# A hybrid attention layer on eight cores: one 128-row block a core becomes two 64-row chunks a core, and the sparse head group works on the rows of x instead of on projected keys and values

## The chip, the cores and the metric

One Trainium2 chip, a program on all 8 cores of it. The time is the device time of the slowest core, in microseconds (us). There is no traffic between the cores: each computes 128 of the 1024 output rows from the whole input.

## The reference, cut to what matters

One layer over x (1024 rows, 2048 columns). With hn = RMSNorm(x), one projection gives everything: `proj = hn @ w_in`, split into A (16 query heads of 64, 2 key and value heads), B (4 heads of 128: bq, bk, bv), the indexer (iq, ik, iw), C (cq) and the gate.

```
A: query chunk c (64 rows) attends to chunks c-2..c, with a bias table and a learned sink
B: isc = sum_h iw_h * relu(iq_h . ik / 8); keys of chunks > the query's own are barred
   idx = top 256 of isc;  logits = bq . bk[idx] / sqrt(128) + bias;  out = softmax(logits) @ bv[idx]
C: softmax(cq . mk / sqrt(128)) @ mv over 256 memory rows, mk and mv = RMSNorm(mem) @ w_mem
h = x + (concat(A, B, C) * silu(gate)) @ w_out;   out = RMSNorm(h)
```

A query in chunk c may see only chunks 0 to c. For B, `bq . bk[t]` is `bq . (hn[t] @ W_k)`, which is also `(W_k @ bq) . hn[t]`, and `p @ (hn @ W_v)` is `(p @ hn) @ W_v`.

## The kernel before, in words

Core c owns the 128-row block c. Its input holds the 8 blocks of x rotated, so that its own block is the last (`OWN`), the one before it is `PREV`, and the rest are all the others, barred by a mask where they lie in the future.

**Splitting.** Every large product is done in three matmuls of rounded fp32 (`three`): high part by high part, high by low, low by high. ScalarE makes the high part of each weight tile (`high`, a copy into `w_hi`), VectorE the low part (`low`, raw minus high into `w_lo`), and GpSimd takes the low part of the tiles for which `by_pool` holds (the ticks beside which VectorE runs a round of the top-k choice). Weight tiles are split up to 3 ticks before use, in rings of four (`NW`), and loaded by the SP queue into raw places, of which there are 4 plus some that are lent for a time. SP issues each load after a wait for the low part of the tile that had the place before.

**The ticks.** A hand-written table of ticks `T_...` sets the order on all engines; a tick is one weight tile.
1. 16 ticks, `keys`: tile k of x is loaded, scaled, split into `hn_hi` and `hn_lo`, squared and added up for the norm, and B's keys of all 1024 rows are built: 4 heads by two banks by three matmuls of 512 columns, 24 a tick.
2. The indexer's queries, its keys, the keys and values of A for two blocks (`T_IQ` to `T_3A`), the four score products, and the norm's chain. Before it, eight banks are copied into `bkT`. That place first held the bias lines VA and VB; so the copies wait for `va_stored` and `vb_stored`.
3. 80 ticks from `T_3A`: steps of five ticks, four with six matmuls (`own_pair`: queries and gate of the own rows) and one with twelve (`values`: B's values of four blocks). Beside them VectorE runs the 32 rounds of the choice: a maximum of eight over 1024 scores (`dve.max`) and their removal (`match_replace`), two rounds a step.
4. 16 ticks `values` for the other four blocks with A's attention beside them; 32 ticks for C's keys and values with B's attention beside them: for each of the 4 heads a 128 x 1024 logit tile, a softmax, 8 transposes and 8 fp32 matmuls with `bv`.
5. 32 ticks of the output product, the residual, the final norm, four stores.

The bias tables of A and B are laid out in DRAM by two copies from DRAM to DRAM (`ta_dram`, `tb_dram`), issued on the SP queue at the end of the first 16 ticks, and read back later.

## Time and profile before

| | us |
|---|---|
| median of 3 runs | 502.42 |
| lowest and highest | 499.23, 536.37 |
| the profiled execution, own time | 497.98 |
| its span (core 0, the slowest) | 496.0 |
| TensorE busy | 448.7 (90%) |
| VectorE busy | 356.8 (72%) |
| ScalarE busy | 271.2 (55%) |
| GpSimd busy | 100.2 (20%) |
| bytes moved by DMA | 100.66 MB, mean 203 GB/s |

The span runs from the first to the last instruction; the execution's own time is 2 us more. PE is TensorE's matmuls, PEld its weight loads, DVE VectorE, ACT ScalarE, POOL GpSimd, SPq the queue from which SP issues transfers. The matmul durations in a row overlap (each is followed by the next before it has drained), so the time that one costs is the distance between the starts of two neighbours.

### The profile page before, as it was taken

To read this page: it belongs to the slowest core of one execution; us is meant where nothing else is said; L and a number is where in the kernel's file an instruction comes from. 1 tells how busy PE (TensorE), PEld (TensorE's weight loads), DVE (VectorE), ACT (ScalarE), POOL (GpSimd) and SP (SyncE) were. 2 spreads that over 40 slices of the span, in tenths; PEclk is the share of its full clock that TensorE was granted. 3 is DMA by queue.
4 is the path that set the end of the run, shared out by engine and by line. 5 is a ranking of instruction groups with operands and counts; after the bars stand their busy time and mean duration, and the time that the engine had idled before them with its cause. 6 is when DMAs were issued, how large, how long until landed. Compare 5 with 4: busy or idle time off the path is not lost.

```text
span 496.0 us, 6257 instructions; the slowest of 8 cores (484.5 to 496.0 us)
## 1 busy us (share of the span) xinstructions
PE 448.7 (90%) x2218; PEld 374.5 (75%) x2218; DVE 356.8 (72%) x654; ACT 271.2 (55%) x406; POOL 100.2 (20%) x50
## 2 busy tenths in 40 slices
PE   7999999806999999999999996979999989999992
PEld 6887788606887777878888775758889988888871
DVE  3674585006425999999999989997786555579893
ACT  5754673005425655666657573635865344477881
POOL 0000000000530354656565543340000000000000
PEclk9999999955999999999999998999999999999997
DMA  6766577454314688998889859635427464989922
GB/s 192 226 210 201 178 234 139 127 146 136 107 44 170 208 252 288 293 316 296 297 244 306 283 190 300 204 96 176 133 63 246 124 185 118 309 269 305 321 99 85
DMA packets 38499, 100.66 MB, mean 203 GB/s; under 512 B 4400, under 2 KB 8512, under 8 KB 38468
## 3 DMA queue, kind: packets, MB, share of 16 engines
q1 hardware_dynamic: 37748, 98.15, 63.6%
q10 hardware_dynamic: 720, 2.11, 1.5%
q8 instruction: 17, 0.28, 0.2%
q14 instruction: 14, 0.11, 0.1%
HBM read 99.16 MB, written 5.29 MB: 211 GB/s over the span
## 4 chain that ended last, share of the span: by engine, by line
PE 42%; DVE 22%; DMA 15%; issue 8%; ACT 7%; SPq 4%; POOL 1%; ACTq 0%; DVEq 0%; POOLq 0%
PE bank L1259 11%; PE bank L1263 11%; PE bank L1261 11%; DVE w_lo L947 8%; DMA w_raw<-w_stream 6%; ACT w_hi L662 4%; DMA w_raw_own<-w_stream 4%; SPq L508 3%; DVE xsq_sum L954 3%; PE bank L1292 3%; DMA xn_raw<-mem_rows 3%; DMA x_raw<-x_turned 2%; DVE W L1046 2%; DVE etmp L1214 2%; PE bank L1367 2%
## 5 line engine op out<-in xcount | busy, mean ns | idle before, releaser
L662 ACT ACTIVATE w_hi<-w_raw 128x512 fp32r<-128x512 f32 (+2 forms) x141 | 112.0, 799 | 76.2 <-PE bank L1263 43.7
L947 DVE TENSOR_TENSOR w_lo<-w_raw,w_hi 128x512 fp32r<-128x512 f32 (+2 forms) x119 | 105.6, 898 | 46.5 <-ACT w_hi L662 46.1
L1259 PE MATMUL bank<-w_hi,hn_hi 128*128 128x512 f32 (+2 forms) x304 | 108.2, 390 | 21.4 <-ACT bkT L737 18.6
L1263 PE MATMUL bank<-w_hi,hn_lo 128*128 128x512 f32 (+2 forms) x304 | 104.4, 378 | 0.0
L1261 PE MATMUL bank<-w_lo,hn_hi 128*128 128x512 f32 (+2 forms) x304 | 104.3, 377 | 0.0
L1259 PEld LDWEIGHTS bank<-w_hi,hn_hi 128*128 128x128 f32 x304 | 58.0, 193 | 34.9 <-ACT bkT L737 19.0
L1261 PEld LDWEIGHTS bank<-w_lo,hn_hi 128*128 128x128 f32 x304 | 58.7, 193 | 11.0 <-issue 1.0
L1263 PEld LDWEIGHTS bank<-w_hi,hn_lo 128*128 128x128 f32 x304 | 58.5, 192 | 10.4
L612 POOL TENSOR_TENSOR w_lo<-w_raw,w_hi 128x1024 fp32r<-128x1024 f32 (+1 forms) x22 | 51.9, 2361 | 60.5 <-ACT w_hi L662 43.3
L1259 PE MATMUL bank<-hn_hi,w_hi 128*128 128x512 f32 x128 | 40.5, 392 | 3.4 <-DVE w_lo L947 3.4
L1261 PE MATMUL bank<-hn_lo,w_hi 128*128 128x512 f32 x128 | 40.1, 390 | 0.0
L1263 PE MATMUL bank<-hn_hi,w_lo 128*128 128x512 f32 x128 | 40.1, 389 | 0.0
L1043 DVE MAX8 top<-W 128x8 f32<-128x1024 f32 x32 | 39.0, 1218 | 0.0
L1046 DVE MATCH_REPLACE8 W<-top,W 128x1024 f32<-128x1024 f32 x32 | 38.7, 1209 | 0.0
L624 POOL TENSOR_TENSOR bkT<-bkT,rstd_b 128x1024 f32<-128x1024 f32 x4 | 9.4, 2393 | 128.4 <-ACT rstd_b L743 128.4
L662 ACT ACTIVATE w_hi<-w_raw_idx 128x1024 fp32r<-128x1024 f32 (+2 forms) x12 | 9.8, 814 | 40.8 <-DMA w_raw_idx<-w_stream 35.1
L1259 PEld LDWEIGHTS bank<-hn_hi,w_hi 128*128 128x128 f32 x128 | 23.9, 188 | 9.2 <-DVE w_lo L947 4.4
L947 DVE TENSOR_TENSOR w_lo<-w_raw_idx,w_hi 128x520 fp32r<-128x520 f32 (+2 forms) x9 | 7.3, 817 | 32.5 <-ACT w_hi L662 32.4
L1263 PEld LDWEIGHTS bank<-hn_hi,w_lo 128*128 128x128 f32 x128 | 24.0, 188 | 5.0
L1261 PEld LDWEIGHTS bank<-hn_lo,w_hi 128*128 128x128 f32 x128 | 24.0, 188 | 5.0
L1259 PE MATMUL bank<-w_hi,yT_hi 128*128 128x512 f32 x64 | 25.5, 399 | 0.2 <-DVE w_lo L947 0.2
L1263 PE MATMUL bank<-w_hi,yT_lo 128*128 128x512 f32 x64 | 25.0, 391 | 0.0
(194 smaller groups left out, 767.2 us busy)
## 6 DMA issues: line engine op xcount, KB each, us to landing
w_raw<-w_stream SPq DMA_DIRECT2D x57, 512.0 KB, 5.5
w_raw<-w_stream SPq DMA_DIRECT2D x81, 256.0 KB, 4.6
x_raw<-x_turned SPq DMA_DIRECT2D x15, 512.0 KB, 5.4
w_raw_own<-w_stream SPq DMA_DIRECT2D x14, 512.0 KB, 5.8
w_raw_out<-w_stream SPq DMA_DIRECT2D x12, 512.0 KB, 5.9
w_raw_early<-w_stream SPq DMA_DIRECT2D x9, 512.0 KB, 4.5
w_raw_idx<-w_stream SPq DMA_DIRECT2D x5, 512.0 KB, 6.4
xn_raw<-mem_rows ACTq DMA_DIRECT2D x4, 512.0 KB, 5.1
```

The source lines that it names most:

```text
L508: sp.dma_start(raw_of(n, 0, w), src).then_inc(s.w_loaded[RAW_AT[n]], 16)
L612: pool.tensor_tensor(w_lo[:, n % NW, 0:w], raw_of(n, 0, w), w_hi[:, n % NW, 0:w].bitcast(F32), ALU.subtract)\
L662: act.activation(w_hi[:, n % NW, 0:w], raw, ACT.Copy).then_inc(s.w_high, 1)
L947: dve.tensor_tensor(dst, raw, hi.bitcast(F32), ALU.subtract).then_inc(s.w_low_dve, 1)
L954: dve.tensor_tensor(xsq_sum[:, :], xsq_sum[:, :], xsq[:, k % 2, :], ALU.add).then_inc(s.xsq_added, 1)
L1043: dve.max(top8[:, :], W[:, :]).then_inc(s.top_max, 1)
L1046: dve.match_replace(W[:, :], top8[:, :], W[:, :], TAKEN).then_inc(s.top_out, 1)
L1214: dve.reciprocal(e, e).then_inc(s.gate_rec, 1)
L1259: pe.matmul(d, hi, r, start=start, stop=False)
L1261: pe.matmul(d, hi, r, start=False, stop=False)
L1263: last = pe.matmul(d, lo, r, start=False, stop=stop)
L1292: last = pe.matmul(bank[6 + f], w, t[:, f, k, :], start=k == 0 and part == 0, stop=k == KT - 1 and part == 1)
```

## The change

- **Rows.** Core c owns chunks c and 15 - c (64 rows each), so every core has the same number of visible chunks. Of the eight key blocks, five (`FIXED`) are used by the high chunk alone on all cores, block 0 by both, and three (`FREE`) serve the low or the high chunk by the core. Which, is a table of three offsets (0 or 256) that TensorE reads into registers; the matmuls of the three free blocks take 256 of 512 columns of an operand (or of a bank) at that offset.
- **B's logits.** For each of the 16 tiles of the model dimension, `turn_queries` ("q") multiplies the tile of the key weights into the queries (4 fp32 matmuls of 128 columns, unsplit weights), and `sparse_logits` ("S") adds to nine slots of logits: block 0 with 512 columns, seven blocks with 256, three matmuls each. B's keys are never built.
- **B's values.** After the softmax, `chosen_rows` ("U") multiplies the transposed probabilities with the rows of x, in 16 tiles of 128 x 1024 from a new input, and `sparse_values` ("V") multiplies the result with the value weights (8 fp32 matmuls a pair of tiles). B's values are never built.
- **Streamed keys.** `hn_hi` and `hn_lo` are a ring of 12 tiles. The own rows and the two chunks ahead of each come as a small input (`xw`, 384 columns).
- **Order.** One list, `PLAN`: 16 Q (indexer queries, A's keys and values, B's queries), 16 IK (the indexer's keys) mixed with the first 5 q and 4 S, then 4 of each with the four score products, then 8 groups of six O (own rows) and one S with q, then 8 O, 16 pairs of memory keys and values (MK, MV) with A's attention beside, 16 T (output rows of A) with C's attention and B's softmax beside, 8 times two U and one V with T between, and the rest of T.
- **Smaller parts.** There are 6 raw places in one ring. The gate's silu is a tanh and one product, the factor 0.5 being in the row scale. A's two sides are kept apart by operands with zeros in the other half (three products of 256 columns where one of 512 stood). The bias lines come from one matmul with a one-hot input; `ta_dram` has 64 rows a head where it had 128, and `tb_dram` is built in five pieces, of 4 heads by 64 rows each.

VectorE in the stage of the choice. Before, two rounds of the choice and the low parts of one step and a half (`top` is the eight maxima, `W` the scores, `w_lo` the low part of a weight tile, `w_raw...` the raw places):

```order
L1043 MAX top_124<-W 128x8
L916 MEMSET pace 128x1
L1046 MATCH_REPLACE W<-top_124,W 128x1024
L947 TENSOR_TENSOR w_lo<-w_raw,w_hi 128x1024
L916 MEMSET pace 128x1
L1043 MAX top_124<-W 128x8
L916 MEMSET pace 128x1
L1046 MATCH_REPLACE W<-top_124,W 128x1024
L947 TENSOR_TENSOR w_lo<-w_raw_idx,w_hi 128x1024
L947 TENSOR_TENSOR w_lo<-w_raw,w_hi 128x512
```

Now, one round, a low part, the low part of the turned queries (`q_lo`), the next round:

```order
L1076 MAX top_142<-W 128x8
L1001 MEMSET pace 128x1
L1079 MATCH_REPLACE W<-top_142,W 128x1024
L1037 TENSOR_TENSOR w_lo<-w_raw,w_hi 128x1024
L1089 TENSOR_TENSOR q_lo<-bank,q_hi 128x512
L1001 MEMSET pace 128x1
L1076 MAX top_142<-W 128x8
L1001 MEMSET pace 128x1
L1079 MATCH_REPLACE W<-top_142,W 128x1024
```

There are 4 rounds, 3 low parts and one `q_lo` in one of the eight groups; GpSimd has the other 3 low parts.

TensorE, late in the program, where the probabilities (`PTB`) meet the rows of x: the end of a tile U, with the registers' offsets, the V of the pair before (8 fp32 matmuls on raw weights) and the start of an output tile:

```order
L1369 MATMUL bank<-PTB_hi,w_hi 128x256
L1371 MATMUL bank<-PTB_lo,w_hi 128x256
L1373 MATMUL bank<-PTB_hi,w_lo 128x256
L1528 MATMUL bank<-w_raw,UT 128x128 x8
L1369 MATMUL bank<-w_hi,yT_hi 128x512
L1371 MATMUL bank<-w_lo,yT_hi 128x512
L1373 MATMUL bank<-w_hi,yT_lo 128x512
```

Nothing like it stood there before; B's values were built with 512 columns a matmul from tile to tile. The SP queue, where the table of B is laid out. Before (behind the last tile of x), and now (amid the weight tiles of the O stage):

```order
L540 DMA ta_dram<-va_dram 2048x1x256
L543 DMA tb_dram<-vb_dram 512x1x1024
L508 DMA w_raw_idx<-w_stream 128x520 x2
L508 DMA w_raw<-w_stream 128x520 x4
```

```order
L603 DMA ta_dram<-line_dram 1024x1x256
L563 DMA w_raw<-w_stream 128x1024
L563 DMA w_raw<-w_stream 128x512
L563 DMA w_raw<-w_stream 128x1024 x3
L608 DMA tb_dram<-line_dram 256x1x128
L608 DMA tb_dram<-line_dram 256x1x640
L608 DMA tb_dram<-line_dram 256x1x128 x3
L563 DMA w_raw<-w_stream 128x1024 x3
```

The core of the diff:

```diff
-def light(n):
-    s, i = divmod(n - T_3A, STEP)
-    return None if i == 0 else divmod(4 * s + i - 1, KT)
...
+def plan():
+    out = [("Q", k) for k in range(KT)]
+    early = 0
+    for k in range(KT):
+        out.append(("IK", k))
+        if k == 2:
+            out.append(("q", 0))
+        if k % 3 == 0 and k > 0 and early < S_EARLY:
+            out += [("q", early + 1), ("S", early)]
+            early += 1
+    for k in range(S_EARLY, S_INDEX):
+        out += [("q", k + 1), ("S", k)]
+    for k in range(S_INDEX, KT):
+        out += [("O", GROUP * (k - S_INDEX) + i) for i in range(GROUP)]
+        out += ([("q", k + 1)] if k + 1 < KT else []) + [("S", k)]
+    out += [("O", i) for i in range(GROUP * (KT - S_INDEX), OWN_TILES)]
+    for k in range(KT):
+        out += [("MK", k), ("MV", k)]
+    out += [("T", i) for i in range(len(T_A))]
+    n = len(T_A)
+    for p in range(8):
+        out += [("U", 2 * p), ("U", 2 * p + 1)]
+        if p > 0:
+            out.append(("V", p - 1))
+        if p < T_BETWEEN:
+            out.append(("T", n))
+            n += 1
+    out += [("T", n), ("V", 7)] + [("T", i) for i in range(n + 1, len(T_ORDER))]
+    return out
...
-            def values(n, half, k):
-                for t in range(4):
-                    cols = slice(P * t, P * t + P)
...
-                    last = three([bank[t]], hn_hi[:, half, k, cols], hn_lo[:, half, k, cols],
-                                 [w_hi[:, n % NW, 0:512]], [w_lo[:, n % NW, 0:512]], k == 0, k == KT - 1)
...
+            def turn_queries(t, k):
...
+                dst = bank[5].rearrange("p (s h q) -> p s h q", s=2, h=BH)
+                for h in range(BH):
+                    last = pe.matmul(dst[:, :, h, :], raw_of(t, P * h, P * h + P), bqT[:, h, :], start=True, stop=True)
+                return last
...
+            def sparse_logits(k, offsets):
...
+                for place in range(NB):
+                    slot = place + 1
+                    dst = bank[slot // 2][:, 256 * (slot % 2):256 * (slot % 2) + 256]
+                    if place == 0:
+                        dst, rhs = bank[0], (hi, lo)
+                    elif place < FIXED:
+                        rhs = hi[:, 256:512], lo[:, 256:512]
+                    else:
+                        rhs = [v[:, bass.ds(offsets[place - FIXED], 256)] for v in (hi, lo)]
...
+                    last = three([dst], *keys_of(k, place), [rhs[0]], [rhs[1]], first, end)
...
+            def chosen_rows(t, i, offsets):
...
+                for c in range(2):
+                    for q, place in enumerate(U_PLACES[b]):
+                        hi, lo = parts(t, 256 * q + P * c, 256 * q + P * c + P)
...
+                            dst = bank[c][:, bass.ds(offsets[place - FIXED], 256)]
+                        last = three([dst], hi, lo, [rhs[0]], [rhs[1]], place == 0, place == NB - 1)
+                return last
...
+            def x_tile(k):
+                if k >= NX:
+                    sp.wait_ge(s.x_low, k - NX + 1)
+                    sp.wait_ge(s.xsq_done, k - NX + 1)
+                sp.dma_start(x_raw[:, k % NX, :], xT[k]).then_inc(s.x_loaded[k % NX], 16)
```

## Rows read from the trace of the kernel before

**Rows 1.** The page, parts 1 and 2: TensorE busy; granted clock in 40 slices
```profile
PE 448.7 (90%) x2218; PEld 374.5 (75%) x2218; DVE 356.8 (72%) x654; ACT 271.2 (55%) x406; POOL 100.2 (20%) x50
...
PEclk9999999955999999999999998999999999999997
```
**Rows 2.** Spans by core: the slowest and the fastest
```profile
core 0: 496.0 us, clock 0.966
...
core 6: 484.5 us, clock 0.974
```
**Rows 3.** Stretches: length, busy us (count) of each engine, granted clock, DMA share, GB/s
```profile
84.00:110.00 26.00, 12.93 (x58) 10.36 (x56) 0.00 (x0) 0.00 (x0) 0.00 (x0) 0.82 0.51 141
...
88.00:92.00 4.00, 4.00 (x19) 3.31 (x18) 0.00 (x0) 0.00 (x0) 0.00 (x0) 1.00 0.27 104
...
163.00:302.00 139.00, 135.91 (x599) 110.11 (x597) 134.89 (x213) 87.78 (x102) 78.66 (x34) 1.00 0.87 273
...
486.90:496.00 9.10, 0.18 (x1) 0.00 (x0) 2.85 (x12) 2.44 (x7) 0.00 (x0) 0.65 0.35 115
```
**Rows 4.** Waits of TensorE: who for whom, us in total, times, longest
```profile
PE bank L1259 <- ACT bkT L737: 18.6, 1, 18.6
```
**Rows 5.** Timeline of TensorE: start us, duration us, engine, line, operation, count
```profile
7.06 0.53 PE L1259 MATMUL bank<-hn_hi,w_hi 128*128 128x512 f32 x1 [1.47 <-DVE w_lo L947]
...
150.59 0.28 PE L1263 MATMUL bank<-w_hi,hn_lo 128*128 128x256 f32 x1
150.71 1.88 PE L1563 MATMUL bank<-ikT,iqT 128*128 128x512 f32 x4
...
152.55 0.28 PE L1261 MATMUL bank<-w_lo,hn_hi 128*128 128x256 f32 x1
...
356.61 0.39 PE L1263 MATMUL bank<-w_hi,hn_lo 128*128 128x512 f32 x1
356.84 0.27 PE L1373 MATMUL bank<-ident,y 128*128 128x128 f32 x1
356.95 0.60 PE L1367 MATMUL bank<-ident,SA 128*128 128x128 f32 x4
357.30 0.47 PE L1259 MATMUL bank<-kz_split,w_lo 128*128 128x512 f32 x1
...
414.04 1.95 PE L1415 MATMUL bank<-bv,PTB 128*128 128x128 f32 x16
415.74 0.71 PE L1259 MATMUL bank<-kz_split,w_lo 128*128 128x512 f32 x2
```
**Rows 6.** Timeline of VectorE, same columns: first stage, then the choice
```profile
61.89 1.22 DVE L954 TENSOR_TENSOR xsq_sum<-xsq_sum,xsq 128x1024 f32<-128x1024 f32 x1
63.02 1.28 DVE L920 SCALAR_TENSOR_TENSOR hn_lo<-x_raw,gT,hn_hi 128x1024 fp32r<-128x1024 f32 x1
...
200.48 1.22 DVE L1043 MAX8 top<-W 128x8 f32<-128x1024 f32 x1
...
201.82 1.21 DVE L1046 MATCH_REPLACE8 W<-top,W 128x1024 f32<-128x1024 f32 x1
202.94 1.25 DVE L947 TENSOR_TENSOR w_lo<-w_raw,w_hi 128x1024 fp32r<-128x1024 f32 x1
204.11 0.68 DVE L947 TENSOR_TENSOR w_lo<-w_raw_own,w_hi 128x512 fp32r<-128x512 f32 x1
204.72 1.22 DVE L1043 MAX8 top<-W 128x8 f32<-128x1024 f32 x1
```
**Rows 7.** Groups by shape: busy us and mean ns, idle before
```profile
L662 ACT ACTIVATE w_hi<-w_raw 128x1024 fp32r<-128x1024 f32 x56 | 59.3, 1061 | 32.7 <-PE bank L1263 20.9 <-DMA w_raw<-w_stream 11.5
...
L645 ACT ACTIVATE hn_hi<-x_raw,gT 128x1024 fp32r<-128x1024 f32 x15 | 17.1, 1143 | 4.8 <-DMA x_raw<-x_turned 4.8
```
**Rows 8.** Transfers: count, KB each, median us to landing; then SP's queue in time
```profile
x_raw<-x_turned SPq DMA_DIRECT2D x15, 512.0 KB, 5.4
...
69.34 3.89 SPq L543 DMA_DIRECT2D tb_dram<-vb_dram  x1
```

More of the change, by code:

```diff
@@ new lines, with halves @@
+FIXED, FREE = 5, 3
+SLOTS = 1 + FIXED + FREE
+SLOT_PLACE = [0] + list(range(NB))
+SLOT_COLS = SLOTS * P
+GROUPS = [(0, P), (P, P * (1 + FIXED))] + [(P * (1 + FIXED + i), P * (2 + FIXED + i)) for i in range(FREE)]
+def halves(core):
+    low = [i <= core // 2 for i in range(1, FREE + 1)]
+    blocks = list(range(FIXED)) + [i if low[i - 1] else FIXED + i - 1 - core // 2 for i in range(1, FREE + 1)]
+    return low, blocks
+OWN_TILES = 3 * KT + KT // 2
+S_EARLY, S_INDEX = 4, 8
+GROUP = 6
+T_A = [(m, half) for half in range(2) for m in range(PAIRS)]
@@ new lines, in first_projections @@
+            def first_projections(t, k):
+                pe.wait_ge(s.xw_low, 2 * k + 2)
+                split_ready(t)
+                own = own_hi[:, k, :], own_lo[:, k, :]
+                start, stop = k == 0, k == KT - 1
+                for b, (a, z) in ((0, (0, IQW)), (1, (IQW + 256, QW))):
+                    hi, lo = parts(t, a, z)
+                    three([bank[b][:, 0:z - a]], *own, [hi], [lo], start, stop)
+                hi, lo = parts(t, IQW, IQW + 256)
+                groups = (own, *((win_hi[:, k, P * c:P * c + P], win_lo[:, k, P * c:P * c + P]) for c in range(2)))
+                for c, rows in enumerate(groups):
+                    last = three([bank[2 + c][:, 0:256]], *rows, [hi], [lo], start, stop)
+                return last
@@ new lines, in sparse_values @@
+            def sparse_values(t, p):
+                pe.wait_ge(s.w_loaded[t % NRAW], loads_of(t))
+                pe.wait_ge(s.u_evA, p + 1)
+                pe.wait_ge(s.u_evD, p + 1)
+                for c in range(2):
+                    rows = UT[:, p % 2, c, :]
+                    for h in range(BH):
+                        last = pe.matmul(bank[6][:, P * h:P * h + P], rows[:, P * h:P * h + P], raw_of(t, 512 * c + P * h, 512 * c + P * h + P),
+                                         start=p == 0 and c == 0 and h == 0, stop=p == 7 and c == 1 and h == BH - 1)
+                return last
```

2245 lines of the change are left out of this document (1215 added, 1030 removed).

## The prediction

> **What bounds the kernel now.** I read the page first: TensorE is busy 448.7 of 496 us [rows 1]. So the end is set by how much TensorE has to do and by the holes in its work. Next, the stretches and the waits, for the holes. There is one large one: TensorE stands for 18.6 us for the copies into bkT [rows 4], and VectorE, ScalarE and GpSimd do nothing in the whole stretch 84 to 110 us [rows 3]. What they wait for is the next weight tile, which lies behind the copy tb_dram from DRAM to DRAM, issued at 69.34 [rows 8]; after it TensorE runs at the lower of its two clock levels, 1.2 GHz, for the rest of the two slices that show a 5 [rows 1], some 9 us of work. The long middle, 163 to 302 us, is balanced: TensorE 135.9 and VectorE 134.9 of 139 us busy, at 273 GB/s with a DMA share of 0.87 [rows 3]. The last matmul ends about 487, and 9.1 us of residual, norm and store follow [rows 3]. The cores span 484.5 to 496.0 us [rows 2] with the same work on each, so about 1% either way is not the program's.
>
> **Prices.** From starts of neighbours [rows 5]: a split matmul of 512 columns 0.23 us (356.61 to 356.84), of 256 columns 0.12 (150.59 to 150.71), an fp32 one of 128 columns 0.21 (16 records are 8 matmuls, 1.70 us), a score product of 512 fp32 columns 0.92 (4 records are 2), four transposes 0.35. VectorE [rows 6]: a round of the choice 2.46 (200.48 to 202.94), a low part of 1024 columns 1.17, of 512 columns 0.61, an x square's addition 1.13. ScalarE 1.06 and 1.14 for a high part [rows 7].
>
> **TensorE's work.** Building B's keys and values was 768 matmuls of 512 columns, 177 us. In their place stand 16 q (0.85 each), 16 S (3 of 512, 21 of 256: 3.21), 8 pairs of U (6.43) and 8 V (1.70): 130 us. Gone too are 24 matmuls for B's logits (5.5) and 32 fp32 ones for its output (6.8); A's logits grow from 5.5 to 8.6, A's keys and values by 48 matmuls of 256 (5.8), A's output by some 3, transposes by 1. In all 46 us less. If nothing else changed and the 18.6 us hole closed with its slow clock (4.5), the span would be 427. It won't be: with less work under it, TensorE no longer covers VectorE and the transfers. So I go by stage, taking for each what is longest in it.
>
> 1. To the first matmul: 7.06 us now with 256 KB tiles; the first tile is now 514 KB plus 192 KB, so 9.5.
> 2. Q, 16 entries. TensorE 3 x 0.12 + 3 x 0.23 + 9 x 0.12 = 2.13. VectorE: low part 1.17, two low parts of 128 and 256 columns about 0.6 (half of the 512 price twice), an addition of 384 columns about 0.5: 2.3. Bytes: 723 KB, at 273/0.87 = 314 GB/s [rows 3] 2.3 us. Three resources at 2.1 to 2.3 never meet exactly: 2.5 an entry, 40 us.
> 3. IK. TensorE has only 32 us (16 x 4 x 0.23, four S, five q). VectorE has 1.2 + 1.13 a tile of x and 0.65 a q: 14 x 2.33 + 3.3 = 36. The ring of three x places gives 5.4 landing [rows 8] + 1.14 + 1.28, over 3: 2.6 a tile. With the row norm's chain of about 2 at the start, 42 us.
> 4. Four q, S and scores: 4 x 4.98 = 20, sums and turns 3, hand-overs over ScalarE and VectorE 5: 28.
> 5. The choice, 8 groups. VectorE: 32 x 2.46 + 23 x 1.2 + 7 x 0.65 + silu and memory norm 3 = 114. TensorE: 48 x 1.38 + 8 x 3.21 + 7 x 0.85 = 98, so VectorE sets it; 118 with waits.
> 6. Eight O (11), evictions, transposes of keys and queries with their splits behind the last round: 17.
> 7. MK and MV: 16 x 2.82 + 8 pairs of A at 2.74 = 67; VectorE needs about 44 there. 70.
> 8. 16 T 22, C and the softmax of B 7.4 on TensorE; VectorE has 16 x 1.17, nine low parts of the probabilities, 10 pieces of logits and small steps, 34. 34 us.
> 9. U and V 51.4 + 13.6, six T 8.3, waits for the evictions of U 3: 76.
> 10. Ten T 13.8 and B's last rows, turned and split in the open, 3: 17.
> 11. End 10 (9.1 now, and one more 512-column piece behind the last matmul).
>
> The sum is 461.5. Counting the kernel before in this way (437 of matmuls, 3 of start, the hole 18.6 with its slow clock 4.5, the end 9) gives 472 of 496: 24 us of small waits that no row names singly. My stages hold about 17 of such; I add 8. Span 470, and 2 us around it as in the profiled execution: **472 us**, against its 497.98 and the median of 502.42.
>
> **Edits put at nothing.** Silu on VectorE loses its reciprocals; in the new order it lies in stages 5 and 6 and is counted there at its new size. One-hot bias lines: 4 fp32 matmuls in Q beside 0.3 us of slack an entry; if that cover is gone, 4 us. The mask's six small transfers and the four of recB: issued 10 entries before they are needed. GpSimd: 25 low parts at 2.4 in stage 5 are 60 of 118 us.
>
> **Two unknown prices.** First, matmuls whose operand or bank column comes from a register: 9 in each S, 18 in each pair of U. No row has one. Their least is the 0.12 of a plain one; their most I take from the dearest small matmul, 0.21: 0.09 more on each. In the choice it is covered (20 us free); in U it is 144 x 0.09 = 13, in the early S 72 x 0.09 = 6. I take 0, nearest to the plain one of the same width. Second, the build of tb_dram. The old one, of 2 MB, ran between 88 and 92 us at 104 GB/s with a DMA share of 0.27 [rows 3], about 4 of 16 engines. The new one is 1.18 MB, so 11 us on those engines, in the middle of stage 5. By rows alone each weight tile issued behind it waits for them; six raw tiles and four split ones are ahead, about 18 us of work, so it is just hidden. I take 2 us of the 4 in stage 5.
>
> The Trainium skill, page "DMA: Bandwidth & Descriptors", section "Why a DMA increments its semaphore by 16 and not by 1", says that a transfer runs on the largest number of engines up to 16 that divides the slowest dimension of both sides. The share of 0.27 agrees with it for the 4 heads of tb_dram; the five new pieces have 4 heads outermost too, and by this rule those engines would carry 2.17 + 0.30 MB in stage 5, at 19.6 GB/s each 126 us where I put 118: 480 in all.
>
> **The rivals.**
> - *Transfers set stage 5* (0.15). About 35 MB (56 tiles, memory rows, both tables built and read) in 118 us is 295 GB/s, against 314 at full share; the four engines carry 0.3 MB more each. For it: the share is 0.87 now with less asked. Against: ten tiles of cushion. Stage 5 would be 130, stages 2 and 3 five more: 489.
> - *The splits at the start run one after the other* (0.12). In Q and IK each tile passes load, ScalarE, VectorE with three places. If they overlap no better than landing plus both splits plus the addition (8.9 over 3, 3.0 a tile of x; 2.9 in Q), 12 us more: 484.
> - *Slower: registers* (0.08). If every matmul with a register offset costs TensorE's sequencer a stop, the U stage, where TensorE has no cover, pays 144 times and the early S 72 times. From 0.19 us each on (41 us) the kernel is slower by 2%; at 0.21 more each, 517. For it: no such matmul has been seen here. Against: the two additions to a register are issued once for two S, and an offset is a field of an address.
> - *The clock falls* (0.03). Where TensorE is busy 83% of a stage, its clock could drop to 1.2 GHz. Then stage 5 is 2 x 98 = 196: 550. Against it: the granted clock stayed at 1.00 from 163 to 302 us [rows 3] and shows its 5s where TensorE had stood still [rows 1].
> - *The change does not do less work* would need the counts to be wrong: 0.
>
> **How the numbers follow.** Forecast 0.62: 472, its own range 453 (no added waits, stage 3 at 36, stage 5 at 114) to 486. With the rivals at 484 and 489 and the upper register price (13 + 6) on top of the forecast, the range that leaves out 2 in 10 is 452 to 502. Two per cent, about what can be told apart here, is 10 us: faster means under 492. The forecast, and most of the first two rivals, lie there: 0.81. Within: 0.10. Slower, over 512: 0.09.
>
> **What the profile will show.** Right: TensorE busy near 400 to 415; no wait over 10 us; the choice stage about 118 us long with VectorE 97% busy and TensorE near 85%; one U pair with V 8.1 us; first S after about 60 us. Wrong: matmul starts in the free blocks over 0.15 us apart (registers), waits of w_hi for w_stream in the choice (transfers), x tiles more than 2.9 us apart (the ring). The forecast fails most easily at stages 2, 3 and 5, where two or three resources are within 10% of each other.

## The result, and the profile after

The changed kernel takes **599.57 us** (median of 10 runs, 591.84 to 606.38) against 500.39 for the kernel before (10 runs): a ratio of 1.195, 95% interval 1.187 to 1.202. The ratio is taken over the fast executions alone, the medians over all ten. The prediction was 472, range 452 to 502, with 0.81 for faster. It missed by 127 us and by the sign.

The page of its profile, the slowest core (6): busy time, then the granted clock and the DMA share in 40 slices.

```profile
span 599.3 us, 6960 instructions; the slowest of 8 cores (579.1 to 599.3 us)
...
PE 470.7 (79%) x2536; PEld 404.1 (67%) x2536; DVE 357.8 (60%) x618; ACT 286.5 (48%) x448; POOL 65.6 (11%) x35
...
PEclk8787786999987789989797886887786888989787
DMA  6743485672567766996495663322655718345062
```

No engine is full: TensorE was at 90% in [rows 1] and is at 79% here, VectorE went from 72% to 60%, and DMA moved 177 GB/s in the mean where it moved 203. This is a kernel that waits. The clock, 9 almost throughout before with two 5s, is 7 and 8 for most of the span.

In this execution four cores (2, 3, 6, 7) show a mean granted clock of 0.77 from 330 to 470 us, the other four 0.87 to 0.93. So the stages are read from core 5, the least disturbed and the fastest. The rows are stages 2 to 10 of the forecast, cut at the first matmul of each (stage 6 at the last matmul of S, 10 at the last of V): length, busy us (count) of each engine, granted clock, DMA share, GB/s.

```profile
8.45:82.83 74.38, 52.52 (x254) 44.50 (x255) 37.55 (x62) 38.85 (x69) 0.00 (x0) 0.77 0.57 172
82.83:130.94 48.11, 39.82 (x219) 33.48 (x217) 41.03 (x48) 36.38 (x45) 0.00 (x0) 0.86 0.63 208
130.94:157.92 26.98, 25.31 (x161) 20.76 (x161) 12.99 (x20) 13.57 (x23) 0.00 (x0) 1.00 0.36 102
157.92:302.28 144.36, 109.10 (x540) 89.96 (x538) 116.15 (x195) 70.06 (x89) 57.67 (x25) 0.87 0.75 236
302.28:328.16 25.88, 17.06 (x78) 14.09 (x78) 23.42 (x32) 16.82 (x27) 7.12 (x4) 0.87 0.58 184
328.16:413.78 85.62, 73.94 (x494) 64.22 (x493) 45.05 (x124) 35.09 (x77) 0.00 (x0) 0.94 0.42 136
413.78:456.75 42.97, 35.06 (x170) 27.86 (x168) 31.40 (x78) 29.00 (x61) 0.00 (x0) 0.92 0.61 203
456.75:552.15 95.40, 80.70 (x549) 74.09 (x550) 33.10 (x31) 29.38 (x33) 0.00 (x0) 0.93 0.47 166
552.15:570.12 17.97, 16.09 (x64) 12.23 (x63) 13.13 (x17) 9.24 (x12) 0.00 (x0) 0.91 0.40 156
```

Beside the forecast (the last two columns belong to the experiments below and are read in the same way: core 5 of `e7_all`, core 1 of `e15_best`; core 1 is the fastest of its execution, whose slowest core spans 519.2):

| stage | forecast | after | five edits | nine edits |
|---|---|---|---|---|
| 1 start | 9.5 | 8.5 | 10.2 | 8.9 |
| 2 Q | 40 | 74.4 | 51.6 | 48.8 |
| 3 IK | 42 | 48.1 | 47.2 | 47.5 |
| 4 q, S, scores | 28 | 27.0 | 27.0 | 27.0 |
| 5 choice | 118 | 144.4 | 127.8 | 126.6 |
| 6 eight O, turns | 17 | 25.9 | 25.2 | 25.6 |
| 7 MK, MV | 70 | 85.6 | 86.5 | 72.2 |
| 8 T, B's softmax | 34 | 43.0 | 44.8 | 40.3 |
| 9 U, V | 76 | 95.4 | 73.8 | 73.8 |
| 10, 11 rest, end | 27 | 27.0 | 24.9 | 24.9 |
| span | 461.5 (+8) | 579.1 | 518.9 | 495.4 |

Seven of the eleven terms are too small by 6 us or more. The mean DMA share doesn't explain them: it is highest in the choice, and 0.75 there, where the kernel before had 0.87 in its middle [rows 3]. TensorE's waits on this core (engine, line, releaser; us, times, longest):

```profile
PE bank L1369 <- DVE w_lo L1037: 37.0, 11, 10.9
PE bank L1369 <- DVE UT L1326: 14.6, 5, 6.5
PE bank L1369 <- ACT aq L875: 10.9, 1, 10.9
PE bank L1629 <- DVE yT_lo L1097: 10.3, 6, 2.4
PE bank L1369 <- ACT gsc L877: 8.4, 1, 8.4
PE bank L1387 <- DVE ST L1194: 6.4, 1, 6.4
```

All of these are hand-overs that come late; where many of them come from is seen in SP's queue, which issues every load in one fixed order. What SP waited for:

```profile
SPq L563 <- DVE w_lo L1037: 111.6, 47, 7.2
SPq L563 <- PE bank L1528: 77.3, 8, 15.7
SPq L563 <- PE bank L1435: 57.0, 11, 10.8
...
SPq L568 <- ACT wsq L704: 30.1, 9, 6.8
```

The largest row is SP running ahead: a raw place is free once its tile is split, and such a wait costs nothing as long as the load still lands in time. The second is a weight tile that can't be asked for because the V tile six loads earlier still lies unsplit in its raw place, the third the same for q, the last the x columns of the first stage. A wait of SP proves no late load by itself; the experiments do. Loads issued late leave TensorE idle, and after a long stand it starts at the lower clock level: on core 6 the granted clock is 1.00 from 182.0 to 184.2 us, TensorE stands 11.85 us, and from 196.2 to 199.2 the clock is 0.50. Its 454 us of busy time on core 5 are 431 in `e15_best` (core 1) for the same matmuls.

The place where this is plainest is the end of the first stage. SP's queue on core 6 (start us, duration us):

```profile
53.16 0.33 SPq L569 DMA_DIRECT2D xw_raw<-x_near_turned  x1
53.54 0.42 SPq L563 DMA_DIRECT2D w_raw<-w_stream  x1
59.87 0.33 SPq L569 DMA_DIRECT2D xw_raw<-x_near_turned  x1
60.25 0.88 SPq L563 DMA_DIRECT2D w_raw<-w_stream  x1
67.54 0.33 SPq L569 DMA_DIRECT2D xw_raw<-x_near_turned  x1
67.92 2.75 SPq L563 DMA_DIRECT2D w_raw<-w_stream  x4
```

and ScalarE there:

```profile
58.52 0.51 ACT L704 ACTIVATE wsq<-xw_raw 128x384 f32<-128x384 f32 x1
64.53 1.06 ACT L733 ACTIVATE w_hi<-w_raw 128x1028 fp32r<-128x1028 f32 x1 [5.50 <-DMA w_raw<-w_stream]
```

Entry by entry: a square ends at 59.0 and VectorE's low parts of the same x columns at 59.9, new x columns go out at 59.87, the weight tile behind them at 60.25, it lands and is copied at 64.53, then comes the next square. The x columns run `i // 3` entries ahead with three places, so from entry 9 on each load of x needs the split and the square of the very entry whose weight tile stands behind it in the queue. Of six raw places hardly more than one is in use. Weight tiles go out at 44.16, 53.54, 60.25 and 67.92, so the stage runs at 6.7 to 9.4 us an entry there. When the x columns are all out (67.92), four tiles go at once.

### The profile page after: what moved, and what is told of

Same layout as the page of the kernel before. It is cut to its first block and busy times, and to the rows that moved or that the text cites. A ratio compares the mean times of both kernels' runs of the same rounds, so it can differ in the third digit from the quotient of the medians.

```text
span 599.3 us, 6960 instructions; the slowest of 8 cores (579.1 to 599.3 us)
## 1 busy us (share of the span) xinstructions
PE 470.7 (79%) x2536; PEld 404.1 (67%) x2536; DVE 357.8 (60%) x618; ACT 286.5 (48%) x448; POOL 65.6 (11%) x35
## 5 line engine op out<-in xcount | busy, mean ns | idle before, releaser
L1037 DVE TENSOR_TENSOR w_lo<-w_raw,w_hi 128x1024 fp32r<-128x1024 f32 (+1 forms) x111 | 137.9, 1245 | 185.8 <-ACT w_hi L733 185.6
L733 ACT ACTIVATE w_hi<-w_raw 128x1024 fp32r<-128x1024 f32 (+1 forms) x136 | 143.4, 1057 | 218.7 <-PE bank L1373 110.4
L1369 PE MATMUL bank<-w_hi,own_hi 128*128 128x512 f32 (+1 forms) x160 | 61.8, 437 | 60.8 <-DVE w_lo L1037 45.4
L677 POOL TENSOR_TENSOR w_lo<-w_raw,w_hi 128x1024 fp32r<-128x1024 f32 x25 | 59.9, 2398 | 249.9 <-ACT w_hi L733 227.3
L1371 PE MATMUL bank<-w_lo,own_hi 128*128 128x512 f32 (+1 forms) x160 | 58.6, 417 | 0.0
L1373 PE MATMUL bank<-w_hi,own_lo 128*128 128x512 f32 (+1 forms) x160 | 58.1, 413 | 0.0
L1369 PE MATMUL bank<-PTB_hi,w_hi 128*128 128x256 f32 (+1 forms) x128 | 42.2, 330 | 16.9 <-DVE UT L1326 16.9
L1371 PE MATMUL bank<-PTB_lo,w_hi 128*128 128x256 f32 (+1 forms) x128 | 41.4, 323 | 0.0
L1373 PE MATMUL bank<-PTB_hi,w_lo 128*128 128x256 f32 (+1 forms) x128 | 41.2, 322 | 0.0
L1369 PE MATMUL bank<-q_hi,hn_hi 128*128 128x256 f32 (+2 forms) x128 | 40.0, 312 | 0.0
```

The costliest lines, as they stand in the source:

```text
L677: pool.tensor_tensor(w_lo[:, ring_of(t), 0:w], raw_of(t, 0, w), w_hi[:, ring_of(t), 0:w].bitcast(F32), ALU.subtract)\
L733: act.activation(w_hi[:, ring_of(t), 0:w], raw_of(t, 0, w), ACT.Copy).then_inc(s.w_high, 1)
L1037: dve.tensor_tensor(dst, raw, hi.bitcast(F32), ALU.subtract).then_inc(s.w_low_dve, 1)
L1369: pe.matmul(d, hi, r, start=start, stop=False)
L1371: pe.matmul(d, hi, r, start=False, stop=False)
L1373: last = pe.matmul(d, lo, r, start=False, stop=stop)
```

## The experiments

The experiments ran in five batches on four chips, and the kernel before ran in each: it takes 518.1 us on chip 10, 497.2 on chip 15, 519.9 on chip 9, 502.2 on chip 15 again and 522.1 on chip 8. Its mean granted clock is 0.96 on chip 15 and 0.88 to 0.89 on the other three. So a kernel is compared by its stages, and as a whole with the kernel before of its own batch. Edits are cut to the lines that carry them. The changed kernel unchanged, in the fourth batch:

> The changed kernel itself, as it is, on the chip on which the mended ones run, since the kernel before alone went from 497 to 520 us between chips. If what the mended kernels gained is theirs and not the chip's, this is 590 to 600 us wherever it runs, stages 72-78, 47-50, 27, 142-153, 25, 84-90, 44, 95-100, 17-20.

Measured: 600.47 us where the kernel before takes 502.2. Core 5 gives 78.5, 47.0, 27.0, 151.4, 25.3, 88.3, 42.9, 94.9, 17.0. Over the 16 cores of the two executions the first stage takes 71.0 to 78.5, the choice 144.4 to 151.4, stage 7 83.6 to 90.6 and U 92.5 to 100.8, the rest within 3.5. So a gain of a few us in one of these four can't be told from one core.

**The first stage.**
```diff
-                    while sent < min(KT, i + 1 + i // 3):
+                    while sent < min(KT, i + 1):
```


> Only the order of SP's loads in the first stage is changed: the turned x columns (xw_raw, three places) are loaded one per entry and no longer i // 3 ahead of the weight tiles. In the changed kernel the first stage takes 74 to 78 us on all cores and from entry 9 on a weight tile is issued only after the square of the x tile of its own entry (issue, 5.5 us to landing, split: 7 to 9 us an entry). Theory 1, loads stand behind waits in one in-order queue: a weight tile then goes out when the x tile three entries back has been squared, so (5.5 + 2.4) over 3 = 2.7 an entry; the first stage takes 44 to 50 us, TensorE's wait for w_lo in it falls from about 35 to under 12, and the whole kernel comes to 565 to 575. Rival 2, the three places and the bandwidth of the start set the stage (it is the ring, not the order): the first stage stays over 68 us and the whole within 1% of 599. Rival 3, the clock costs the stage its time: the granted clock stays under 0.9 in it and the stage gains less than 10 us.

Measured: 575.15 (ratio 1.111; the kernel with constants of the same batch, below, 598.28, 1.156). First stage 48.6 to 54.1 us, the other stages much as they were (the choice 149 to 156); the wait for w_lo in it 12.0 on core 5 (21.0 before the edit) and granted clock 0.87 instead of 0.77. So 23 us of the miss are one expression in SP's order. Rivals 2 and 3 fall: the clock is still under 0.9, but the stage gained far more than 10. Most cores stay over the 44 to 50 that theory 1 expected, and the stage still isn't at 40.

**Registers.**
```diff
-  offsets = [pe.value_load(free_s[0:1, f:f + 1], min_val=0, max_val=256) for f in range(FREE)]
+  offsets = [0, 0, 0]
```


> Every operand and bank column that TensorE takes from a register (9 matmuls of each S, 18 of each pair of U) has a fixed offset 0 instead: the same matmuls on the wrong half of the queries for some key blocks, so the result is not that of the reference. Theory 1 (registers cost nothing, the losses are waits in queues): the whole within 1% of 599, starts in the free blocks the same 0.11 us apart where the clock is 1.00. Rival 4 (a register offset costs TensorE's sequencer a stop): at 0.09 us each 216 uncovered ones give 19 us, 580; at 0.19 and more, 560 or less.

Measured: 598.28 us, against 599.57 and 600.47 for the changed kernel on other chips; the stages of cores 0 and 5 are within 2 us of what its runs show. The trace of the changed kernel says the same by its starts. Core 5, second tile of a U pair: its first block is the last fixed one (from 481.35), the next, shown here, is the first free one:

```profile
481.74 0.28 PE L1369 MATMUL bank<-PTB_hi,w_hi 128*128 128x256 f32 x1
481.86 0.28 PE L1371 MATMUL bank<-PTB_lo,w_hi 128*128 128x256 f32 x1
481.98 0.28 PE L1373 MATMUL bank<-PTB_hi,w_lo 128*128 128x256 f32 x1
```

0.12 us apart, like those of 256 columns with a fixed place (0.11 to 0.13). The price taken as 0 is 0 within what can be told here; 0.09 us on each would have been 19.

**The tables' copies: place, then shape.** On core 6, SP in the choice:

```profile
152.74 2.01 SPq L603 DMA_DIRECT2D ta_dram<-line_dram  x1
158.61 7.06 SPq L563 DMA_DIRECT2D w_raw<-w_stream  x5
165.71 16.05 SPq L608 DMA_DIRECT2D tb_dram<-line_dram  x5
181.81 14.68 SPq L563 DMA_DIRECT2D w_raw<-w_stream  x7
```

The issue of five pieces holds the queue 16 us, and TensorE has no matmul from 184.3 to 196.2. On core 5 the issue takes 19.2 us; the DMA share is 0.63 meanwhile, and from 180 to 195, when the late weight tiles are fetched, it is 0.98 at 308 GB/s. So late issue and full engines follow each other here. First the pieces were spread over the stage of the scores:
```diff
-TA_BUILD_AT, TB_BUILD_AT = AT["O", 4], AT["O", 8]
+TA_BUILD_AT = AT["S", 7]
+TB_BUILD_AT = [AT["q", 5], AT["S", 4], AT["q", 6], AT["S", 5], AT["q", 7]]
```


> Only the places of the copies from line_dram into tb_dram and ta_dram are changed: the five pieces of tb one entry apart in the stage of the scores (it moves little data, DMA share 0.32 between 140 and 160 us), ta at the end of that stage. In the changed kernel SP stood 15.3 us in the issue of four tb pieces, from 166.4 to 181.8, and TensorE had 8 to 13 of 20 us of work in 180 to 200. Theory 1 (queue): the weight tiles behind no longer wait for that issue, the choice stage goes from 144-150 to 134-140 us, the whole to 588-592. Rival 2 (the bytes are the price, wherever they stand): the hole moves to the stage of the scores, which grows from 27 to 35 or more, and the whole stays within 1% of 599. Rival 3, the choice is held elsewhere (memory norm's steps in ScalarE's order): the choice stage gains less than 4 us.

Measured: 595.68, no change that can be told; the stage of the scores 38 to 44 us instead of 27, the choice 129 to 140. Rival 2: the hole moves with the copies. Then their shape, in the old place: the four lines are stored four times, each shifted by 16, and one store serves 16 rows.
```diff
-sp.dma_start(tb_dram[:, :, a:z], AP(line_dram, ..., [[LINE, BH], [-1, CHUNK], [1, z - a]]))
+sp.dma_start(tb_dram[:, :, a:z].rearrange("h (b q) k -> (h b) q k", b=4),
+             AP(lineb_dram, ..., [[LINE, 4 * BH], [-1, 16], [1, z - a]]))
```


> The copies into tb_dram stand where they stood, with the same bytes, but their slowest dimension is 16 and no longer 4: the lines of the four heads are stored four times, each 16 columns further right, and a row of the store then serves 16 query rows. Cost of it: four more stores of 24 KB. In the changed kernel the issue of four pieces held SP for 15.3 us and the next weight tiles landed after 11 us; moving the copies to the stage of the scores moved 15 us with them (that stage 27 to 42 us, the choice 151 to 135), so the price is that of the copies, not of the place. Theory 1a (few engines carry them: the price is the four): the issue of the pieces takes under 4 us, the choice stage 132 to 138 us instead of 144 to 153, the whole 583 to 588. Theory 1b (their small packets cost as much on 16 engines): the choice stage stays over 144 and the whole within 1% of 598.

Measured: 589.88 (ratio 1.186 +- 0.004, against 1.195 unchanged; the changed kernel takes 600.47 on this chip). The issue does shrink, on core 6

```profile
155.17 3.33 SPq L611 DMA_DIRECT2D tb_dram<-lineb_dram  x5
```

(6.7 on core 5), which is 1a; but the choice is still 136 to 151 us. Neither expectation holds whole. The copies land no sooner: 8 to 11 us after their issue before, 7 to 18 now. What stands in the choice now is ScalarE's waits for the memory rows (18.6 us in 4, core 5) and TensorE's for aq and gsc (17.5): two holes seem to lie over each other.

**The memory norm.**
```diff
-PIECE_AT = [AT["O", i] for i in (3, 6, 9, 12)]      # square at n + 2, MEM_RSTD_AT O 15, MEM_TURN_AT O 20
+PIECE_AT = [AT["O", i] for i in (3, 8, 13, 18)]     # square at n + 4, MEM_RSTD_AT O 24, MEM_TURN_AT O 30, QUERY_AFTER_MEM 14 instead of 12
```


> Only the distances in the memory norm are changed: each of its four pieces is squared four entries after its load is asked for instead of two, and the pieces are five entries apart instead of three; the row of 1/rms is turned ten entries later. In the changed kernel ScalarE stood 16.1 us in 4 waits for these loads (landing 6.6 us), with the high parts of weight tiles and the eviction of aq behind it, and TensorE waited 10.9 us for that eviction. Theory 1 (in-order queues): ScalarE's waits for xn_raw fall under 5 us, TensorE's wait for aq under 3, the choice stage goes from 144-150 to 132-138 us and the whole to 585-590. Rival 2 (transfers set the stage: the loads are late because the DMA engines are full): the waits move to w_raw and the stage keeps over 142 us. Rival 3 (VectorE's rounds set it): VectorE's busy share in the stage would have to be over 0.9 already; it was 0.8, so no gain can come before the late tiles are mended.

Measured: 595.74, choice 143 to 153: nothing gained, though ScalarE's waits for xn_raw are gone, and TensorE's for aq and gsc fell from 19.3 to 5.7 us on core 5. In their place (core 5, choice):

```profile
ACT w_hi L733 <- DMA w_raw<-w_stream: 38.5, 15, 18.4
```

That is the other hole, the copies' (26.3 with 11.3 the longest in the changed kernel). Alone the one is worth nothing and the other little; together they should be worth more.

**The U stage.** Core 6, ScalarE, VectorE and TensorE between two pairs:

```profile
502.05 1.06 ACT L733 ACTIVATE w_hi<-w_raw 128x1024 fp32r<-128x1024 f32 x1 [1.44 <-DMA w_raw<-w_stream]
503.01 0.67 ACT L977 ACTIVATE UT<-bank,gT 128x512 f32<-128x512 f32 x1
503.14 1.23 DVE L1037 TENSOR_TENSOR w_lo<-w_raw,w_hi 128x1024 fp32r<-128x1024 f32 x1 [1.27 <-ACT w_hi L733]
504.28 0.74 DVE L1326 TENSOR_SCALAR UT<-bank,gT 128x512 f32<-128x512 f32 x1
505.17 0.77 PE L1369 MATMUL bank<-PTB_hi,w_hi 128*128 128x512 f32 x1 [4.46 <-DVE UT L1326]
```

The eviction, for which TensorE stands, is behind the split of a tile that no one needs yet, and that split waits for its load. Two edits, one at each cause: q and V loaded three tiles later in SP's order (`LOADS = sorted(tiles, key = t if split else t + 3.5)`), so that their raw place is held for less; and the evictions of U written ahead of `split(n)` on both engines.

> Only the order of loads is changed: a tile that is used unsplit (q and V, which hold their raw place until TensorE is done with them) is loaded three tiles later. In the changed kernel SP waited 79 us in 8 waits for V to be used and 56 us in 11 for q, up to 16.1 us each, and the U stage took 95 to 101 us where TensorE has 76 of work. Theory 1 (these waits of the one queue make the loads late): SP's waits for L1528 fall by half, U comes to 84-90 us, the choice gains 0-4, the whole 585-590. Rival 2 (the ring of four split places and the order on ScalarE set the U stage, loads are early enough): U stays at 93 or more and the whole within 1% of 598. Rival 3 (the transfers are slow in themselves): the landing of x_rows stays over 5.5 us and the waits move to DMA.

Measured: 565.85, ratio 1.136. U 80.3 to 82.0 us, SP's waits for V (L1528) 32.3 instead of 77.3 and for q (L1435) 19.1 instead of 57.0 on core 5, the choice 135 to 144. More than was expected, since it helps the choice too.

> Only the place of the evictions of U is changed: on ScalarE and VectorE they stand ahead of the split of the same entry and no longer behind it. In the changed kernel TensorE waited for UT 5 times (16.9 us on core 6, 14.6 on core 5), since VectorE's part ends one high part, one low part and its own 0.74 us after the last matmul of U. Theory 1 (order on the two engines): these waits fall to under 5 us in all, U comes to 84-90 us, the whole to 586-591. Rival 2 (the tile to be split is late anyway, and the eviction was only queued behind a load): then the waits are of w_lo instead of UT in the same places and U gains less than 4 us.

Measured: 574.84, ratio 1.160, more than expected. U 74.1 to 78.9; no wait for UT is left among the large ones. On core 5 the one edit gives 15 us of U, the other 20, and both (next) 22: they are two ends of one delay.

**Together.**

> All five edits together: x columns one per entry in the first stage, the memory norm's squares four entries after their loads, tb's copies on 16 rows, q and V loaded three tiles later, U's evictions ahead of the splits. Theory 1 (waits in in-order queues, which add up or hide each other): first stage 50-53, choice 125-132, U 80-86; the whole 530 to 545. If the parts hide each other as far as the single runs say: e3 alone gave nothing in the choice; with tb mended it should give 6 to 10. Rival (after the queues are mended the clock and the chains of the softmaxes are left): the stages of the memory keys (84-90), of the softmax (44) and of the turned keys (25) keep their times, 35 us above the forecast in sum, whatever is done to the loads. Theory clock: granted clock over 0.92 when the waits are gone; if it stays at 0.86, the clock doesn't hang on the waits.

Measured: 528.09, ratio 1.060 (1.055 to 1.064), 2 us below the range, as U gained more than expected; beside the 600.47 of the changed kernel on the same chip it is 72 us. Its cores show a mean granted clock of 0.90 to 0.92, at the edge of what the theory on the clock asked. The stages are in the table. U on core 5, with TensorE never idle and the clock at its upper level:

```profile
420.28:494.04 73.76, 73.76 (x549) 69.89 (x550) 34.42 (x32) 30.21 (x33) 0.00 (x0) 1.00 0.69 222
```

As the rival said, stages 6 to 8 keep their times. To see whether the memory norm's edit is in it:

> The five edits without the one on the memory norm, which alone had moved the waits and gained nothing in the choice (144 to 153 us). Theory 1 (two waits in one stretch hid each other: the tables' copies and the memory norm's loads): with the loads mended the memory norm's steps in ScalarE's order cost the choice 6 to 10 us, so 134-142 us against 128-133 with all five, and the whole 533 to 538. Rival (they cost nothing, VectorE or the bytes set the stage by now): the choice within 3 us of 128-133 and the whole within 1% of 528.

Measured: 536.46, choice 133 to 144 us, the median of the cores 137.5; the next kernel, on the same chip and with the edit (and two more in other stages), 127 to 135, median 132.5. So it is worth some 5 us once the copies are mended, a little under what was expected, and the ranges touch. The chip is another than that of `e7_all`, so the 8 us between their medians are not used.

**The rest of the first stage, and A's chain.** In stage 7 TensorE waits six times for `yT_lo` (10.3 us): `A_V_AT` stands one entry behind the turn of the pair before, in the same bank. One entry later it stands two behind. In the first stage each weight tile now goes out in front of the x columns of its entry instead of behind them.
```diff
-A_V_AT = [n + 5 for n in A_L_AT]
+A_V_AT = [n + 6 for n in A_L_AT]
...
+                    if i + 3 < KT:
+                        tile(i + 3)
+                        xw_tile(i + 3)
```


> On top of the five edits: weight tiles of the first stage are asked for three entries ahead of their own x columns (all six places are used), and A's weighted values stand one entry later. With the five edits the first stage took 51 to 52 us and TensorE waited in it 4.3 us for the fifth tile (asked for at 14 us, after a square) at a DMA share of 0.81; in the stage of the memory keys TensorE waited 10 us in 6 waits for yT_lo, 2.4 and 1.2 in turn. Theory 1: the first stage comes to 44-48 us, the memory keys from 87 to 78-82, the whole from 528 to 512-520. Rival (the first stage is bound by its bytes, 11.6 MB at 245 GB/s, and the wait for yT_lo turns into one for y of the same length): first stage over 50, memory keys over 85, the whole within 1% of 528.

Measured: 514.22 beside 519.9 for the kernel before, ratio 0.989 (0.986 to 0.992). Stage 7 takes 72.0 to 73.0 instead of 83.6 to 88.3 in `e13` on the same chip. Core 5 of `e13_all_but_mem`, then of this run:

```profile
300.63:388.38 87.75, 76.69 (x494) 66.66 (x492) 45.17 (x124) 35.26 (x78) 0.00 (x0) 0.90 0.41 132
294.46:367.38 72.92, 69.63 (x493) 61.62 (x492) 45.22 (x124) 35.84 (x77) 0.00 (x0) 0.97 0.56 159
```

That is 15 us for one number: 8 us less idle (the waits for yT_lo fell from 10.0 to 3.1), and the same matmuls 7 us shorter at a clock of 0.97 instead of 0.90. The first stage stays at 49 to 53 us. That does not show the rival right, for the edit moved each weight tile by one load only. The fifth tile still stands behind the first wait for a square (core 5):

```profile
14.16 0.33 SPq L574 DMA_DIRECT2D xw_raw<-x_near_turned  x1
14.54 0.43 SPq L568 DMA_DIRECT2D w_raw<-w_stream  x1
```

The six places are not filled ahead, as the expectation had it. Whether bytes (DMA share 0.86) or this order hold the stage at 50 is open.

> The five edits, the weight tiles ahead in the first stage and A's weighted values one entry later (514 us against 520 for the kernel before, ratio 0.989), and two more: C's second weighted values one entry later (TensorE waited 3.0 us there for yT_lo) and q loaded two tiles late instead of three (it waited 5.0 us for one). Theory 1 (each is a wait in a queue of fixed order, in the open): 3 and 2 to 5 us less, ratio to the kernel before 0.975 to 0.985. Rival (by now VectorE and the bytes hold the choice, so the wait moves): ratio within 0.989 +- 0.005, choice 127 to 134 as it was.

Measured: 516.59 (510.65 to 521.08) on a chip where the kernel before takes 502.2, ratio 1.027 +- 0.009. The expected 0.975 to 0.985 is missed, and a ratio on another chip than `e11` says nothing on the two edits. The stages do: stage 8 40.3 to 41.4 instead of 43 to 45, the choice 126.5 (core 1) to 139.0. Beside `e7_all` on the same chip the four further edits give some 12 us. The mended kernel takes about 515 on either chip (mean clock 0.90 on chip 9, 0.93 on chip 15), while the kernel before, dense in matmuls, varies by 20 (0.88 and 0.96). So it is 1% faster than the kernel before on chip 9 and 3% slower on chip 15.

**The same hole in the kernel before.** Its 18.6 us [rows 4] were put down to the copy tb_dram on 4 engines.

> The kernel before, with one edit: its copy into tb_dram (2 MB, slowest dimension 4 heads) reads four shifted copies of the line, so that its slowest dimension is 16. Nothing else is touched. Theory 1a (few engines carry such a copy and the loads behind it wait for these): the next weight tiles land some 10 us earlier, TensorE's wait for bkT falls from 18.6 us to under 8, and with the clock it brings back the kernel comes to 475 to 485. Rival (the wait hangs on the queue of SP, on ta_dram's 2 MB copy or on the x tiles in front): the wait stays over 14 us and the kernel within 1% of before.

Measured: 516.71 against 519.86, ratio 0.994 (0.990 to 0.997). The wait is down to 0.9 to 6.8 us by core (2.1 on core 5), and little came of it. The granted clock of this run (core 0, the same two stretches as in [rows 3]):

```profile
84.00:110.00 26.00, 25.06 (x120) 20.89 (x118) 8.10 (x13) 7.00 (x12) 0.00 (x0) 0.98 0.72 165
163.00:302.00 139.00, 139.00 (x531) 115.39 (x531) 125.88 (x190) 77.02 (x80) 70.88 (x30) 0.81 0.78 250
```

531 matmuls where [rows 3] has 599 in the same 139 us, with TensorE never idle.

> The kernel before itself, as it is, for its profile on this chip: one run of the same call with the copy on 16 rows took away the wait of 18.6 us for bkT and gained only 0.6%, at a granted clock of 0.88 in the mean and 0.81 from 150 to 300 us. Theory clock (the hole's gain is given back by the clock): here, with its hole, the kernel before shows 1.00 or near it in that stretch. Rival (that chip grants 0.81 in dense stretches to whatever runs): it shows 0.81 there too, and then the hole's gain went elsewhere.

> The kernel before with its copy on 16 rows once more, beside a profile of the kernel before on the same chip. Theory (the wait for bkT was 18.6 us in the open): 0.96 to 0.98 of the kernel before if the clock in the long middle is the same in both; 0.99 or more if the middle runs slower here than in the kernel before.

Measured, on chip 15: the kernel before 501.69 us, wait for bkT 14.4 to 19.4 by core, clock (core 6)

```profile
163.00:302.00 139.00, 135.65 (x603) 110.36 (x602) 134.76 (x212) 87.45 (x101) 75.60 (x32) 1.00 0.84 268
```

and with its copy on 16 rows 495.13, ratio 0.988 (0.983 to 0.994), a smaller gain than expected, wait 8.8 to 13.1. There the clock stays at 0.98 to 1.00 and the time follows the wait: some 6 us less of waiting, 7 in all. On the chip of `e10` the unchanged kernel was not profiled, but the clock of its cores is on record: 0.88 in the mean over 13 executions, as in the ten of `e10` itself. So the theory that the clock gave the gain back falls; that chip grants less to the kernel with its hole too. Where the gain went, perhaps slower matmuls that had already covered the copy, is open. Last, the copies put where the DMA engines have 0.18 to 0.32 to do:

> The kernel before with its copies of both bias tables asked for 9 and 12 tiles later, one after the other, where its DMA engines are busy 0.18 to 0.32 of the time, tb's on 16 rows. With tb's copy on 16 rows in its old place the wait for bkT fell from 17.7 to 13.0 us only and the kernel by 1.2%. Theory (the loads behind the copies in SP's one queue are what TensorE waits for): wait for bkT under 6 us, 0.955 to 0.975 of the kernel before. Rival (the wait hangs on the x tiles and the hand-over of eight banks, whatever is copied): wait over 10 us, 0.985 or more.

Measured: 521.97 against 522.05. The wait for bkT is gone and one of 14.9 us (core 5, for `iw`; 4.2 to 11.5 on six others) stands some 25 us later: as in `e2`, the copy takes its hole along. No version beats the kernel before by 2%; the best times are 495.1 (`e16`, beside 502.2) and, of the changed kernel, 514.2 (`e11`, beside 519.9) and 516.6 (`e15`, beside 502.2).

## Why the prediction was wrong, step by step

- **The work was right or near it.** TensorE's 98 us in the choice were 109 at a clock of 0.87, VectorE's 114 were 116.2, U and V 73.8 in the mended kernel where 76 was put with 3 of waits, the start, stage 4 and the tail within 2 us. The registers cost nothing. The sign "TensorE busy 400 to 415" failed (454 on core 5, 431 after all edits), and the clock is only part of it: in stage 2 of `e15_best` TensorE is busy 43.2 us at a clock of 0.97, where 34 were counted.
- **Stage 2, "three resources at 2.1 to 2.3 never meet exactly: 2.5 an entry"** is the step that failed most, +34 us. It counted the resources and never the order in which SP asks for them. The part "of each queue it is moved past" had to be answered for `while sent < i + 1 + i // 3` with three places: written out for entry 9, load of w waits for the square of x 9. 23 us of it are shown by `e1`; 9 are left after all edits, at a DMA share of 0.86 (the forecast had 314 GB/s, the stage moved 263 at best), and their cause was not separated.
- **Stage 9, "waits for the evictions of U 3"**: +19. A tile used unsplit holds its raw place until TensorE is done; in the kernel before every weight tile was split, so no row of it showed that, but the diff did. And the evictions stood behind a split that no one needed yet. `e5` and `e6` mend one each, and both together bring the stage to 73.8.
- **Stage 5, VectorE-bound at 118**: +26. VectorE idled 28 us of 144, behind tiles that were late. "The build is just hidden, 2 us" failed: the forecast set 11 us of transfer against the tiles ahead, not the 16 to 19 us for which the issue held the queue. Of the memory norm only VectorE's share was counted, not its place in ScalarE's order. Its loads land after 6.6 us in the median and were used two entries, 2.8 us, later.
- **Stages 6, 7, 8**: +9, +16, +9. Sums of matmuls with hand-overs guessed. In stage 7 a chain (y turned, high, low, next product in the same bank) was one entry short, 15 us by `e11`; in 6 TensorE waits 6.4 for the evictions of ST; in 8 there are three waits of some 2.5 each. Those of 6 and 8 were read from rows and, but for one in 8, left as they were.
- **The 8 us of unmodelled waits** came from the kernel before, where they are what no row names; a new order has its own.
- **The rivals.** "Splits at the start one after the other" had the place and 2.9 us an entry, the trace 4.6, by the order of loads around the ring of three. "Transfers set stage 5" had the sign (waits of w_hi for w_stream, 26.3 us on core 5). The mean share of 0.75 speaks against bandwidth as the whole cause, but behind the copies the engines ran at 0.98, and in the mended kernel the stage is at 0.87; what part bytes have in its last 9 us is open. "The clock falls" (0.03) priced a whole stage at 1.2 GHz; the clock in fact fell by parts all over. The slower case was one on registers; the one that came true, late loads in a fixed order, wasn't on the list.
- **The rule on engines.** The forecast cited the Trainium skill, "DMA: Bandwidth & Descriptors", section "Why a DMA increments its semaphore by 16 and not by 1": a transfer runs on the largest number of engines up to 16 that divides the slowest dimension of both sides. With 16 in place of 4 the issue fell from 16.05 to 3.33 us, which fits it; the number of engines was not read, and the copies landed no sooner. The forecast's 126 for stage 5 by this rule counted bytes on four engines; the stage took 144, and the price seen was that of the queue behind the issue.

Of the 118 us that the stages of core 5 lie above the forecast, the edits give back some 84 (579.1 to 495.4, the fastest core of each; the device times fall by as much, 600.5 to 516.6 on chip 15). The 34 that stay are stages 2, 3, 5, 6 and 8, and why stage 3 takes 47.5 and the choice 126.6 was not tried.

## What to carry to other kernels

When a change reorders loads, write SP's queue out for one late step of each stage: which place each load needs, what frees it, and what stands behind it. A sum of busy times is a floor; to come near it here, every load would have to be asked for a landing time (5.5 to 6.5 us) plus a split (2.3, through GpSimd 3.5) ahead. Small steps put in front of large ones on an in-order engine should be checked in pairs, since two holes in one stretch can hide each other: in the choice the one edit alone measured as nothing and the other as 1 to 2% of the kernel. And read the granted clock of both kernels on every chip before comparing: the kernel before moved by 4 to 5% between chips, the mended one hardly.

## What the runs showed of the hardware

- A copy from DRAM to DRAM in runs of 512 B and 2.5 KB held SP's issue 16 to 19 us for 1.18 MB at a slowest dimension of 4, and 3.3 to 6.7 at 16. Moving it moved the hole, in both kernels (`e2`, `e17`).
- A granted clock of 0.81, between the two levels of 1.2 and 2.4 GHz (0.5 and 1.0). In `e10` all of the middle of core 0 is at it; there matmuls of 512 columns start 0.26 us apart, where [rows 5] have 0.23. In the changed kernel's profile cores 2, 3, 6 and 7 average 0.77 for 140 us, and core 6 has 0.81 from 340 to 350 us, in which TensorE is never idle. The Trainium skill, "TensorE: Matmul & The Clock Gate", section "Seeing it yourself", tells of a limiter that takes a die to 13/16 of its clock once three of its cores run dense matmuls. 0.81 agrees. That it comes with every dense kernel doesn't: the kernel before ran the same stretch at 0.98 to 1.00 on all eight cores in two executions ([rows 3] and `e14`), and where 0.81 came in the changed kernel it came on two cores of each die.
- The level depends on the chip: the kernel before shows a mean granted clock of 0.96 on chip 15 and 0.88 to 0.89 on chips 8, 9 and 10, and takes 497 to 502 us on the one and 518 to 522 on the others.
- The price of a stand is its length and the clock after it: `e11` took 7 us of waits away in stage 7 and got 15.
